# A hybrid convolution and gated-linear-attention layer on Trainium2: one of eight convolution blocks summed by taps on VectorE, all float32 weights cast by their DMA into 22 slots, bfloat16 copies stored over five tiles, all transposes on TensorE

## The chip, the cores and the metric

The kernel runs on all 8 cores of one Trainium2 chip, each core on its own 4096 of the 32768 tokens (two sequences of 2048), with no exchange between cores. The metric is the device time of one execution in microseconds, taken from the slowest core.

## The reference

`x` is (16, 2048, 1024) in float32. One layer:

```
h = rms_norm(x, norm_g)
c_val, c_gate, c_z, q, k, v, g_lr, g_r, m_conv, m_gla = split(h @ w_in)
# branch A
u = c_val * sigmoid(c_gate)
u = depthwise causal conv, 31 taps, 1024 channels (u) + conv_b
y_conv = (silu(layer_norm(u)) * silu(c_z)) @ w_conv_out
# branch B
log_a = log_sigmoid(g_lr @ gate_w2 + gate_b) / 16
o = gated linear attention, 4 heads (q, k: 128, v: 256 wide)
y_gla = (rms_norm(o, gla_norm_g) * silu(g_r)) @ w_gla_out
# merge
x = x + (sigmoid(m_conv) * y_conv + sigmoid(m_gla) * y_gla) @ w_out
return rms_norm(x, final_g)
```

The weights come in float32; the kernel multiplies in bfloat16.

## The kernel before, in words

**Tiles.** A core works through 8 tiles of 512 tokens. Within a tile the order on TensorE is: 8 pairs of GLU projections (gate and value, `glu`), values (`values`), the 31-tap convolution of 8 blocks of 128 channels (`conv`), queries and keys, the output gate (`wide`), the attention chunks with the 16 projections for `c_z` and `m_conv` as fillers between them, the merge (conv out, merge gate, GLA out, for each of 8 column blocks), and the output projection. Every engine has a program written out by hand in that order, and waits on semaphores; nothing is scheduled at run time.

**Convolution.** The GLU result of a block (`u[:, c]`) is copied by 4 DMAs into `u4`, four shifted copies on 4 partition groups (`shift`, L1358 to L1365), so that the 31 taps of a block are 32 matmuls with 32 columns of weights each, four at a time side by side in the array (L421). The weights of a block are built on VectorE in tile 0 (`conv_weights`, L885) and stored. ScalarE evicts each block twice: scaled with bias into `U1` (L767) and squared into `HP` (L776). VectorE casts `U1` into `HP` (L959). `conv_sums` (L434) adds both over the channels on TensorE, for two blocks at a time. The last of these sums, for blocks 6 and 7, comes behind the first query projection; the means, GpSimd's subtraction (L1276), VectorE's scaling (L976) and ScalarE's Silu (L700) hang on it.

**Weights.** 96 units of 128 x 1024 make up one tile's weights. All are read anew in each tile, into a ring of `NB` = 16 slots (`wn`), in the order of their use. The class `Weights` plans the ring: which slot, whether a load is `fresh` (float32, from the input) or from the bfloat16 copy `w_b` in HBM, and in which tile a unit is stored there (`stored_in`). GpSimd issues the fresh loads, whose DMA casts (`fetch`, L1165), SyncE all others (`load_weights`, L1325) and the stores (`store_weights`, L1349). Fresh loads per tile: 88, 56 and 37 in tiles 0, 1, 2; stores 40, 19 and 37. The 8 GLA-out units of tile 0 are an exception: SyncE loads them as float32 into `wf`, and VectorE (L875) or ScalarE (L636) cast them with `gla_norm_g` folded in (`casts`). A load waits until the slot's last user is done and its store has landed. GpSimd runs 14 units ahead of the unit it is at, SyncE 16.

**Transposes.** Three tensors need one: the normed input (`hb` to `hT`, 4 per tile, for the next tile), the keys (`ks` to `kts`, per chunk of 128 tokens) and the attention output (`on` to `agla`, 4 per tile). Before a switch they go over TensorE and a ScalarE eviction (L366 with L651, L461 with L714, L496 with L694), after it over SyncE's transposing DMAs: keys and output from tile `XBAR` = 3 on, the input for tile `XBAR_X` = 4 on.

**Output.** `U1` also takes the residual (`load_residual`, waits for `d_cz`), the sum and the norm; it is stored from there, and a tile's convolution evictions wait for the store of the tile before.

## Time and profile before

| | us |
|---|---|
| median of 3 runs | 1511.94 (1510.97 to 1512.93) |
| profiled execution, its own time | 1507.56 |
| its span, first to last instruction, slowest core (core 0) | 1506.0 |
| spans of the 8 cores | 1495.5 to 1506.0 |
| TensorE matmuls busy | 1439.4 (96%) |
| VectorE busy | 695.7 (46%) |
| ScalarE busy | 618.8 (41%) |
| GpSimd busy | 458.5 (30%) |

The profiled execution took 1.6 us more than its span, and 4.4 us less than the median. Busy times are unions, so a group of matmuls that overlap counts once. In the rows further down, PE is TensorE's matmuls, PEld its weight loads, DVE VectorE, ACT ScalarE, POOL GpSimd, SP SyncE; "q" behind a name is its queue of DMA issues. `<-` in a tile name means "written from", behind a number or in brackets it names what ended a wait.

### The profile page before, as it was taken

Reading aid. Unit: us, or ns where it says so; the run is one execution under the profiler, and the core shown is the slowest. Engines: PE = TensorE matmul, PEld = TensorE weight load, DVE = VectorE, ACT = ScalarE, POOL = GpSimd, SP = SyncE. Lnnn points to the kernel's source line nnn. Section 1 sums busy time; section 2 is a strip of 40 time slices with the busy share of each in tenths; the row PEclk is TensorE's granted clock in tenths of the full one; section 3 lists DMA queues with packets and bytes.
Section 4 is the critical chain, followed back from the end, with each engine's and each line's share of the span. In section 5 each row is a group of like instructions: output and inputs, shape, how many; then the busy total and the mean of one; then the engine's idle time right before and its main releaser. Section 6 shows DMA issues by size and latency. Waiting matters only on the chain.

```text
span 1506.0 us, 27903 instructions; the slowest of 8 cores (1495.5 to 1506.0 us)
## 1 busy us (share of the span) xinstructions
PE 1439.4 (96%) x8720; PEld 677.6 (45%) x8720; DVE 695.7 (46%) x1050; ACT 618.8 (41%) x1089; POOL 458.5 (30%) x649
## 2 busy tenths in 40 slices
PE   3988989999899999999999999999999999999997
PEld 1433534445444454444444454444544444444543
DVE  2535535364253653535535454435535355354533
ACT  2434534455234552445333453325424453334521
POOL 5026441254421544104331232203331043212313
PEclk9998999999999999999999999999999999999999
DMA  9996999969989799895968669595786759686571
GB/s 209 270 228 100 219 226 299 232 117 210 235 272 257 184 236 234 284 298 148 254 187 288 194 179 282 153 317 146 218 246 228 240 157 244 190 295 190 153 225 64
DMA packets 223230, 327.88 MB, mean 218 GB/s; under 512 B 67952, under 2 KB 100848, under 8 KB 223088
## 3 DMA queue, kind: packets, MB, share of 16 engines
q1 hardware_dynamic: 198176, 280.73, 61.1%
q0 software_dynamic: 24912, 45.36, 19.2%
q8 instruction: 76, 1.25, 0.3%
q14 instruction: 66, 0.54, 0.1%
...
## 4 chain that ended last, share of the span: by engine, by line
PE 82%; DMA 7%; issue 3%; POOL 2%; SPq 2%; ACT 1%; DVE 1%; POOLq 0%; DVEq 0%; ACTq 0%
PE ps_pb L352 45%; PE ps_pb L401 13%; PE ps_pb L534 7%; PE ps_pb L421 7%; PE ps_pb L515 6%; DMA sb_wn<-w 4%; DMA w_b<-sb_wn 2%; SPq L1365 1%; DMA sb_U<-x 1%; PE ps_pb L477 1%; PE ps_pb L486 1%; PE ps_pb L474 1%; POOL sb_U L1276 1%; POOL sb_wn L1165 1%; SPq L1349 1%
## 5 line engine op out<-in xcount | busy, mean ns | idle before, releaser
L352 PE MATMUL ps_pb<-sb_hT,sb_wn 128*128 128x512 bf16 x3072 | 693.7, 380 | 8.1 <-DMA sb_wn<-w 6.6
L352 PEld LDWEIGHTS ps_pb<-sb_hT,sb_wn 128*128 128x128 bf16 x3072 | 297.3, 98 | 361.7 <-issue 21.2
L401 PE MATMUL ps_pb<-sb_wn,sb_hT 128*128 128x512 bf16 x1024 | 231.6, 385 | 12.4 <-DMA sb_wn<-w 6.1
L1276 POOL TENSOR_TENSOR sb_U<-sb_U,sb_FP 128x512 f32<-128x512 f32 x64 | 91.9, 1455 | 289.3 <-DVE sb_FP L967 288.8
L401 PEld LDWEIGHTS ps_pb<-sb_wn,sb_hT 128*128 128x128 bf16 x1024 | 100.1, 99 | 137.9 <-issue 23.5
L1165 POOL DMA_DIRECT2D sb_wn<-w x173 | 95.8, 563 | 170.6 <-PE ps_pb L401 68.9
L515 PE MATMUL ps_pb<-sb_big,sb_wn 128*128 128x512 bf16 x512 | 122.6, 383 | 9.7 <-DMA sb_wn<-w 9.7
L1238 POOL TENSOR_TENSOR sb_yb<-sb_FP 128x512 bf16<-128x512 f32 x64 | 81.1, 1269 | 156.2 <-DVE sb_FP L1046 156.2
L1224 POOL TENSOR_SCALAR sb_Rbf<-sb_Tst,sb_gar 128x256 bf16<-128x256 f32 x128 | 75.3, 604 | 162.0 <-DVE sb_Tst L1014 161.9
L352 PE MATMUL ps_pb<-sb_big,sb_wn 128*128 128x512 bf16 x512 | 120.0, 383 | 2.3 <-DVE sb_wn L875 2.1
L421 PE MATMUL ps_pb<-sb_big,sb_wn 128*32 128x512 bf16 x2048 | 116.4, 380 | 0.0
L534 PE MATMUL ps_pb<-sb_wn,sb_yb 128*128 128x512 bf16 x512 | 113.0, 379 | 0.0
L821 ACT ACTIVATE sb_FP<-ps_pb 128x512 f32<-128x512 f32 x64 | 38.0, 594 | 156.5 <-PE ps_pb L352 156.5
L743 ACT ACTIVATE sb_FP<-ps_pb 128x512 f32<-128x512 f32 x64 | 38.1, 597 | 140.8 <-PE ps_pb L352 140.7
L895 DVE SCALAR_TENSOR_TENSOR sb_hb<-sb_xa,sb_ssx,sb_Gn 128x1024 bf16<-128x1024 f32 x30 | 38.5, 1285 | 118.9 <-POOL sb_ssx L1211 115.5
L908 DVE SCALAR_TENSOR_TENSOR sb_u<-sb_FP,ps_pb 128x512 bf16<-128x512 f32 x64 | 43.8, 685 | 102.3 <-PE ps_pb L352 91.8
L976 DVE TENSOR_TENSOR sb_U<-sb_U,sb_FP 128x512 f32<-128x512 f32 x64 | 84.0, 1350 | 10.6 <-POOL sb_U L1276 10.6
L1014 DVE SCALAR_TENSOR_TENSOR sb_Tst<-sb_Tst,sb_gar,ps_pb 128x256 f32<-128x256 f32 x128 | 53.0, 477 | 74.5 <-PE ps_pb L486 74.5
L1046 DVE SCALAR_TENSOR_TENSOR sb_FP<-sb_FP,ps_pb 128x512 f32<-128x512 f32 x64 | 43.9, 686 | 84.3 <-PE ps_pb L352 84.2
L515 PEld LDWEIGHTS ps_pb<-sb_big,sb_wn 128*128 128x128 bf16 x512 | 49.6, 98 | 68.2 <-issue 12.0
L421 PEld LDWEIGHTS ps_pb<-sb_big,sb_wn 128*32 128x32 bf16 x2048 | 56.1, 97 | 52.1 <-issue 5.3
L352 PEld LDWEIGHTS ps_pb<-sb_big,sb_wn 128*128 128x128 bf16 x512 | 50.2, 98 | 64.1 <-issue 4.8
...
## 6 DMA issues: line engine op xcount, KB each, us to landing
...
sb_big<-sb_u SPq DMA_DIRECT2D x256, 135.0 KB, 3.7
...
```

The costliest lines, as they stand in the source:

```text
L352: i = e.matmul(pb[b][:], lhsT=wap[:, kc * 128:(kc + 1) * 128], rhs=src[:, kc, :], start=(kc == 0), stop=(kc == 7))
L401: i = e.matmul(pb[b][:], lhsT=hT[:, t % 2, kc, s * 128:(s + 1) * 128], rhs=wap[:, (kc % 2) * 512:(kc % 2) * 512 + 512], start=(kc == 0), s ...
L421: i = e.matmul(pb[b][32 * g:32 * g + 32, :], lhsT=wap[:, g * 256 + j * 32:g * 256 + j * 32 + 32], rhs=u4[:, c, g, 4 * j:4 * j + 512], star ...
L515: i = e.matmul(pb[b][:], lhsT=wap[:, kc * 128:(kc + 1) * 128], rhs=aconv[:, kc, :], start=(kc == 0), stop=(kc == 7))
L534: i = e.matmul(pb[b][:], lhsT=yb[:, kc, s * 128:(s + 1) * 128], rhs=wap[:, (kc % 2) * 512:(kc % 2) * 512 + 512], start=(kc == 0), stop=(kc ...
L976: e.tensor_tensor(out=U1[:, c, :], in0=U1[:, c, :], in1=FP[:, RS, :], op=ALU.mult).then_inc(d_lm, 1)
L1014: e.scalar_tensor_tensor(out=Tst[:, h, :], in0=Tst[:, h, :], scalar=gar[:, h, s:s + 1], in1=pb[2 + h // 2][:, (h % 2) * 256:(h % 2) * 256 ...
L1046: e.scalar_tensor_tensor(out=FP[:, c % 4, :], in0=FP[:, c % 4, :], scalar=1.0, in1=pb[b][:], op0=ALU.add, op1=ALU.mult).then_inc(d_wgo, 1)
L1165: e.dma_start(out=slot(g), in_=w_f[g % N_U]).then_inc(s_wq[W.slot[g]], 16)
L1224: e.tensor_scalar(out=Rbf[:, j % 2, h, :], in0=Tst[:, h, :], scalar1=gar[:, h, s:s + 1], scalar2=1.0, op0=ALU.mult, op1=ALU.mult).then_inc ...
L1238: e.tensor_tensor(out=yb[:, c, :], in0=FP[:, 4 + c % 4, :], in1=FP[:, c % 4, :], op=ALU.add).then_inc(g_yb, 1)
L1276: e.tensor_tensor(out=U1[:, c, :], in0=U1[:, c, :], in1=FP[:, MU, :], op=ALU.subtract).then_inc(g_ln, 1)
```

## The change

One block of channels, the last, leaves TensorE's convolution. Its GLU comes first (the GLU units are packed so that `u[:, 0]` is that block and `u[:, c + 1]` block c), and VectorE sums its 31 taps in float32 in two accumulators `acc`, 32 instructions per tile, spread over the GLU (11), value (10) and convolution (11) stages. ScalarE evicts that block last, from `acc`. The ring gets 22 slots, of which the built convolution weights of tile 0 take none: they are built in `U1` and stored from there, and in tile 0 ScalarE's evictions into `U1` wait for those stores. `wf`, `casts` and the staged loads go; `gla_norm_g` is applied in the eviction of the transposed attention output, now two instructions. All fresh loads go through GpSimd, which runs 20 ahead and has four more places to issue them. Fresh loads per tile become 88, 48, 40, 28, 12; stores 40 and the 7 convolution units, then 8, 12, 16, 12. No transpose goes over a DMA.

```diff
-XBAR = 3
-XBAR_X = 4
-NB = 16
-NS = 3
-LEAD = 3
+NB = 22
+N_PE = 7
-TE = 3
+TE = 5
...
-    return (1, 2, 2)[LATE.index(u) % 3] if u in LATE else 0
+    return (0, 3, 2, 4, 0, 3, 2, 1, 0, 3, 4, 2, 0, 3, 4, 1)[u % 16] if u >= U_Q(0) else 0
+GLU_TAPS = (0, 1, 1, 1, 2, 2, 2, 2)
+VALUE_TAPS = (1, 1, 1, 1, 1, 2, 1, 2)
+CONV_TAPS = (2, 2, 2, 2, 2, 1, 0, 0)
...
+        acc = big[:, 15232:17280].bitcast(F32).rearrange("p (k t) -> p k t", k=2)
...
             def scores(t, s):
-                if t >= XBAR:
-                    return
                 open_bank(6, a_kt, nth(t, 4, s))
...
-                for c in range(8):
+                for c in range(N_PE):
                     conv(t, c)
                     if c in (2, 4, 6):
                         conv_sums(t, c // 2 - 1)
...
-                    if more and t + 1 < XBAR_X and 2 <= c < 6:
+                    if more and 2 <= c < 6:
                         x_transposes(t + 1, c - 2)
...
             def o_evict(t, s):
+                for k in range(2):
+                    i = e.activation(out=av[:, :, k, :], in_=ov[:, :, k, :], func=AF.Copy, scale=pp[:, 24 + k:25 + k])
...
                 for c in range(8):
-                    q.wait_ge(p_cm, nth(t, 8, c))
+                    if c < N_PE:
+                        q.wait_ge(p_cm, nth(t, N_PE, c))
+                        summed = pb[conv_bank(c)][:]
+                    else:
+                        q.wait_ge(d_tp, nth(t, 32, 31))
+                        summed = acc[:, 0, :]
                     if t > 0:
                         q.wait_ge(s_out[c // 2], 16 * t)
+                    else:
+                        q.wait_ge(s_cs[c // 4], 16 * (4, N_PE - 4)[c // 4])
...
+            def taps_of(t, first, count):
+                for k in range(first, first + count):
+                    q.wait_ge(d_u, nth(t, 8, 0))
+                    if t > 0:
+                        q.wait_ge(a_cs, nth(t - 1, 8, 7))
+                    if k < 2:
+                        e.tensor_scalar(out=acc[:, k, :], in0=u[:, 0, k:k + 512], scalar1=tapd[:, k:k + 1],
+                                        scalar2=1.0, op0=ALU.mult, op1=ALU.mult).then_inc(d_tp, 1)
+                    elif k < KTAPS:
+                        q.wait_ge(d_tp, nth(t, 32, k - 2))
+                        e.scalar_tensor_tensor(out=acc[:, k % 2, :], in0=u[:, 0, k:k + 512],
+                                               scalar=tapd[:, k:k + 1], in1=acc[:, k % 2, :],
+                                               op0=ALU.mult, op1=ALU.add).then_inc(d_tp, 1)
+                    else:
+                        q.wait_ge(d_tp, nth(t, 32, 30))
+                        e.tensor_tensor(out=acc[:, 0, :], in0=acc[:, 0, :], in1=acc[:, 1, :],
+                                        op=ALU.add).then_inc(d_tp, 1)
...
                 for c in range(8):
-                    casts(t, U_CONV(c))
                     conv_cast(t, c)
+                    taps_of(t, sum(GLU_TAPS) + sum(VALUE_TAPS) + sum(CONV_TAPS[:c]), CONV_TAPS[c])
...
             (GpSimd)
-            fetch(0, 0)
+            fetch(0, 0, NB)
...
+                for i in range(0, 8, 2):
+                    fetch(t, U_GR(0) + i)
                 for s in range(4):
                     if s < 3:
                         state_bf16(t, s + 1)
...
             (SyncE)
+            def store_conv(c):
+                q.wait_ge(d_bc, c + 1)
+                e.dma_start(out=w_b[U_CONV(c)], in_=conv_rows(c)).then_inc(s_cs[c // 4], 16)
...
-                for uid in range(U_V(0), U_CZ(0)):
+                for uid in range(U_V(0), U_CONV(0)):
                     load_weights(t, uid)
-                    if uid == U_GR(0):
-                        k_transpose(t)
+                if t == 0:
+                    for c in range(N_PE):
+                        store_conv(c)
+                for uid in range(U_CONV(0), U_CZ(0)):
+                    load_weights(t, uid)
```

## Rows read from the trace of the kernel before

**Rows 1.** Windows, by tile: length, busy us of each engine, granted clock, DMA share, GB/s
```profile
0.00:241.60 241.60, 197.42 (x1181) 91.66 (x1182) 105.73 (x147) 101.67 (x167) 95.25 (x160) 0.96 0.96 212
130.00:150.00 20.00, 20.00 (x104) 9.90 (x103) 5.93 (x13) 10.02 (x23) 6.89 (x13) 0.88 0.27 37
241.60:432.90 191.30, 183.19 (x1138) 87.04 (x1136) 87.39 (x130) 82.00 (x143) 73.89 (x114) 0.99 0.92 216
432.90:617.40 184.50, 180.89 (x1138) 86.89 (x1136) 85.67 (x130) 81.85 (x143) 63.39 (x95) 1.00 0.89 236
617.40:793.20 175.80, 175.80 (x1057) 82.51 (x1056) 83.42 (x130) 72.36 (x131) 45.70 (x60) 1.00 0.77 233
...
1320.90:1506.00 185.10, 174.37 (x1045) 81.89 (x1042) 83.56 (x130) 63.60 (x119) 45.50 (x53) 0.98 0.60 187
```
**Rows 2.** Waits of TensorE in tile 1: total us, times, longest
```profile
PE ps_pb L515 <- DMA sb_wn<-w: 4.2, 2, 4.0
...
PE ps_pb L401 <- ACT sb_sgr L707: 1.4, 1, 1.4
```
**Rows 3.** Timeline of TensorE: transposes of keys (L461) and of the output (L496)
```profile
343.19 0.39 PE L461 MATMUL ps_pb<-sb_identb,sb_ks 128*128 128x128 bf16 x4
343.41 1.89 PE L352 MATMUL ps_pb<-sb_hT,sb_wn 128*128 128x512 bf16 x8
345.14 0.61 PE L496 MATMUL ps_pb<-sb_identb,sb_big 128*128 128x128 bf16 x8
345.58 0.59 PE L352 MATMUL ps_pb<-sb_hT,sb_wn 128*128 128x512 bf16 x2
```
**Rows 4.** Timeline, end of tile 4's convolution, TensorE and ScalarE
```profile
847.38 0.40 PE L434 MATMUL ps_pb<-sb_sgr,sb_onesb 128*32 128x512 bf16 x4
847.64 1.91 PE L421 MATMUL ps_pb<-sb_big,sb_wn 128*32 128x512 bf16 x32
849.48 1.90 PE L352 MATMUL ps_pb<-sb_hT,sb_wn 128*128 128x512 bf16 x8
851.31 0.40 PE L434 MATMUL ps_pb<-sb_sgr,sb_onesb 128*32 128x512 bf16 x4
...
847.69 0.69 ACT L767 ACTIVATE sb_U<-ps_pb,sb_pp 128x512 f32<-128x512 f32 x1 [0.52 <-PE ps_pb L421]
848.27 0.68 ACT L776 ACTIVATE sb_sgr<-ps_pb,sb_pp 128x512 bf16<-128x512 f32 x1
```
**Rows 5.** Groups by line, VectorE and ScalarE: busy us, mean ns, idle before
```profile
L694 ACT ACTIVATE sb_big<-ps_pb 128x1024 bf16<-128x1024 bf16 x12 | 12.2, 1018 | 0.0
L914 DVE TENSOR_TENSOR_SCAN sb_FP<-sb_scanm,sb_FP 128x512 f32<-128x512 bf16 x32 | 39.0, 1218 | 0.0
L908 DVE SCALAR_TENSOR_TENSOR sb_u<-sb_FP,ps_pb 128x512 bf16<-128x512 f32 x64 | 43.8, 685 | 102.3 <-PE ps_pb L352 91.8 <-ACT sb_FP L743 9.3 <-issue 1.2
L1059 DVE SCALAR_TENSOR_TENSOR sb_U<-sb_U,sb_ssx,sb_Gf 128x1024 f32<-128x1024 f32 x32 | 40.9, 1282 | 12.7 <-POOL sb_ssx L1247 12.4 <-issue 0.3
L959 DVE CAST sb_sgr<-sb_U 128x512 bf16<-128x512 f32 x64 | 27.4, 428 | 106.6 <-ACT sb_U L767 106.6
```
**Rows 6.** One line of VectorE (L976): duration ns min/median/max
```profile
L976 DVE TENSOR_TENSOR sb_U<-sb_U,sb_FP x64: 676/1152/5551, 113.5 to 1398.5; 128x512 f32<-128x512 f32 x64
```
**Rows 7.** DMA queues, 30 to 130 us: packets, MB, share of 16 engines (q0 casts)
```profile
q0 software_dynamic: 5375, 9.79, 63.5%
q1 hardware_dynamic: 9155, 13.22, 42.5%
```
**Rows 8.** Timeline of tile 0: GpSimd's subtraction and wait, SyncE's stores
```profile
112.06 1.26 POOL L1276 TENSOR_TENSOR sb_U<-sb_U,sb_FP 128x512 f32<-128x512 f32 x1
...
142.87 2.34 POOL L1224 TENSOR_SCALAR sb_Rbf<-sb_Tst,sb_gar 128x256 bf16<-128x256 f32 x4 [13.93 <-DVE sb_Tst L1014]
...
77.58 16.50 SPq L1349 DMA_DIRECT2D w_b<-sb_wn  x14
```
**Rows 9.** Stores of the whole span: us from issue to landing
```profile
DMA to landing us min/median/max: 2.1/4.6/21.2
```

More of the change, by code:

```diff
@@ L73, in __init__ @@
         n = n_tiles * N_U
-        self.n = n
+        self.built = [g < N_U and is_conv(g) for g in range(n)]
+        self.seq = [g for g in range(n) if not self.built[g] and g % N_U != U_CONV(N_PE)]
+        self.n = len(self.seq)
+        self.early = len([g for g in self.seq if g < EARLY])
         self.fresh = [g < EARLY and not is_conv(g % N_U) and stored_in(g % N_U) >= g // N_U for g in range(n)]
-        self.built = [g < N_U and is_conv(g) for g in range(n)]
-        self.slot = [g % NB for g in range(n)]
-        self.keep = [g < EARLY and stored_in(g % N_U) == g // N_U for g in range(n)]
-        self.stage, self.stage_use, self.engine, self.cast = {}, {}, {}, {}
+        self.keep = [g < EARLY and not is_conv(g % N_U) and stored_in(g % N_U) == g // N_U for g in range(n)]
+        self.slot = {}
         self.land, self.store_no, self.stores_before, self.prev = {}, {}, {}, {}
-        casts = {"D": 0, "A": 0}
         landed, stored, last = {}, {}, {}
-        staged = []
-        for g in range(n):
-            sl = self.slot[g]
+        for i, g in enumerate(self.seq):
+            sl = self.slot[g] = i % NB
             self.prev[g] = last.get(sl)
@@ L88, in __init__, with at @@
             last[sl] = g
-            if self.fresh[g] and is_gla(g % N_U):
-                k = len(staged)
-                self.stage[g], self.stage_use[g] = k % NS, k // NS + 1
-                self.engine[g] = "A" if k % 2 else "D"
-                casts[self.engine[g]] += 1
-                self.cast[g] = casts[self.engine[g]]
-                staged.append(g)
-            elif not self.built[g]:
-                way = (sl, self.fresh[g])
-                landed[way] = landed.get(way, 0) + 1
-                self.land[g] = landed[way]
+            way = (sl, self.fresh[g])
+            self.land[g] = landed[way] = landed.get(way, 0) + 1
             if self.keep[g]:
                 stored[sl] = self.store_no[g] = len(self.store_no)
-        self.staged = staged
-        self.stored_at = {g % N_U: g for g in range(n) if self.keep[g]}
+        self.stored_at = {g % N_U: g for g in self.seq if self.keep[g]}
+    def at(self, t, uid):
+        g = t * N_U + uid
+        return g if g < 0 else len([x for x in self.seq[:g] if x < g])
 class Queue:
@@ L618, in scalar_program @@
             next_bank = turn.next
-            turn_cast = {"next": 0}
-            def casts(t, uid):
-                while turn_cast["next"] < len(W.staged) and W.staged[turn_cast["next"]] <= t * N_U + uid + LEAD:
-                    g = W.staged[turn_cast["next"]]
-                    turn_cast["next"] += 1
-                    if W.engine[g] != "A":
-                        continue
-                    if W.prev[g] is not None:
-                        q.wait_ge(*unit_done(W.prev[g] // N_U, W.prev[g] % N_U))
-                    if W.stores_before[g] is not None:
-                        q.wait_ge(*store_done(W.stores_before[g]))
-                    q.wait_ge(s_wf[W.stage[g]], 16 * W.stage_use[g])
-                    q.wait_ge(c_pp, 16)
-                    for k in range(2):
-                        i = e.activation(out=by_half(slot(g), k), in_=by_half(wf[:, W.stage[g], :], k), func=AF.Copy,
-                                         scale=pp[:, 24 + k:25 + k])
-                    i.then_inc(a_wc, 1)
             def x_squares(t, s):
@@ L755, in scalar_program @@
                     for s in range(4):
-                        casts(t, U_V(half) + s)
                         if half == 1 and s % 2 == 1:
@@ L832, in scalar_program @@
                 next_bank()
-                casts(t, U_WO(0))
                 if more:
@@ L943, in values @@
                         b = value_bank(4 * half + s)
-                        casts(t, U_V(half) + s)
-                        if t == 0:
+                        if t == 0 and 4 * half + s < N_PE:
                             conv_weights(4 * half + s)
```

222 lines of the change are left out of this document (60 added, 162 removed).

## The prediction

> **What bounds the kernel now.** I read the windows by tile first [rows 1]. The reader should see two regimes. Tile 3 stands for four like it (3 to 6, 175.8 or 175.9 us): TensorE is busy for the whole window at granted clock 1.00, so they take exactly what its instructions take, and no other engine or DMA counts (DMA share 0.77). Tile 7 has the same work and a tail. Tiles 0 to 2 are longer, 241.6, 191.3 and 184.5 us, at DMA shares 0.96, 0.92 and 0.89. Next, TensorE's waits: in tile 1 it waits mostly for float32 weights [rows 2]. Tiles 0 to 2 also have the transposes on TensorE. So removing TensorE work counts everywhere, adding it counts where it is full, and the supply of weights counts in tiles 0 to 2 alone.
>
> **TensorE's own work.** The block that leaves took from 847.64 to 849.38 or so, 8 steps of 0.217: 1.74 us [rows 4]. Over 8 tiles that is -13.9.
> The transposes: four of keys hold the next projection back by 343.41 - 343.19 = 0.22, eight of the output by 345.58 - 345.14 = 0.44 [rows 3]; eight of the input have the same shape, so also 0.44. Keys move in 5 tiles, 4 groups each: 20 x 0.22 = 4.4. Outputs: 20 x 0.44 = 8.8. Inputs, for tiles 4 to 7: 16 x 0.44 = 7.0. Sum +20.2. The net is **+6.3**; per full tile it is +4.4 - 1.74 = +2.7, and the DMA transposes that go were hidden under a full TensorE and give nothing back.
> The Trainium skill (TensorE: Matmul & The Clock Gate, Part 4) has a transpose at about 275 ns in one kernel's context. By that the 368 added ones would be 101 us, not 20. The trace disagrees: the instruction is shown as 0.22 us long, but eight in a row cost 0.44 together [rows 3].
>
> **The last channel sum.** ScalarE evicts in order, and the summed block is last. Before, it starts on block 6 at 847.69, 0.31 behind the sums on TensorE, squares at 848.27, and has TensorE's whole block 7 (1.74) to get ahead [rows 4]. Now block 7 follows at once: with 0.58 per instruction its eviction starts at 848.86, its square at 849.45, ending at 850.13. TensorE has then only one query projection ahead of the sum that needs both and is there at 847.38 + 0.26 + 1.83 = 849.47. It stands for at least 0.66 and with the semaphores some 0.8 us, in each tile. Lower bound 0 (if another order hid it), upper 1.7 (VectorE's cast of 0.43 [rows 5] and a slower eviction from SBUF). I take 0.8 x 8 = **+6.4**. What is behind the sum (means, GpSimd's subtraction) shifts with it, no more.
>
> **The taps.** None is in the trace. The nearest row is L1059, same operation with two SBUF inputs, 1282 ns for 1024 columns: 0.64 for 512, +22 us of VectorE per tile, from 83 to 105 of 176 [rows 1, 5]. In the GLU stage a step of TensorE is 3.45 us, and VectorE holds at most 0.69 + 1.22 + 0.64 with a scan, less with two taps; in the value stage 1.73, against 0.69 + 0.64; in the convolution 1.8, against 0.43 + 1.28 = 1.71 [rows 5]. It fits, narrowly in the last, and the accumulation is over after block 5. I cost it at 0. The cover is thin: if a tap took L976's median of 1.15 [rows 6], 5 steps would each be 0.9 late, 4.6 per tile, 37 in all. Its durations reach from 0.68 to 5.55 us, and it runs in the one stage in which GpSimd works through its subtractions L1276 beside it. In the stages of the taps GpSimd only issues DMAs and copies the halo. So my value is the first end, and the other stays a rival. What the Trainium skill says (SBUF — State Buffer, Who interferes with whom) would make this rival bite only where GpSimd reads SBUF; L1059, at 1282 for twice the columns, does not speak against it; a run with taps would test it.
> ScalarE gets 16 evictions more in a late tile, at no more than 1.02 each [rows 5], at most 16 us; at 72 of 176 busy [rows 1] and with tiles 1 and 2 carrying most of them without a TensorE wait on one, 0. What hides them are the fillers between the chunks.
>
> **The supply of weights, tiles 1 and 2.** Prices: 63.5 us of all 16 engines for 5375 packets, 144 each, so 37 casts: 1.70 us per cast. The other queue: 42.5 us for 13.22 MB, 3.2 us per MB, so 0.84 for a bfloat16 unit, load or store [rows 7]; 6.3 MB of input, residual and output 20; the shifts 4.3 MB 14. Tile 1 before: 56 casts 95, 40 loads 34, 19 stores 16, 34: 179 us in 180 of TensorE work. Tile 2: 63 + 50 + 31 + 34 = 178. Both are at the limit, as their shares say. After: tile 1 48 casts 82, 47 loads 39, 8 stores 7, 32: 160; tile 2 68 + 46 + 10 + 32 = 156; tile 3 48 + 56 + 13 + 32 = 149; tile 4 132. All below 178.6, what TensorE needs in a tile now (175.9 + 2.7), and 22 slots carry a dense stretch. Before, tile 1 stood 191.3 - 180.3 = 11.0 above its work with transposes, tile 2 4.2. Of that 1.4 is ScalarE's lateness behind GpSimd's interleaved issues [rows 2], which the change leaves; I leave 1 in each tile. **-13.2**. Tiles 3 and 4 now have such issues too: +0.5 each, **+1**.
>
> **Tile 0.** DMA work to its end. Before: 88 float32 units 150, 40 stores 34, input, constants and residual 27, shifts 14, some prefetch: 231 of 241.6. In addition there is a hole: from 130 to 150 us the share is 0.27 [rows 1]; GpSimd is 13.9 us in a wait for the state [rows 8] with only 14 units ahead. After: the stores are 47 (+6), the shifts 2 less, the deeper prefetch 4 more; the hole goes, since GpSimd has issued 20 ahead: -15. That would be -7. By TensorE's own path: the conv weights now stand in U1, and ScalarE's first eviction waits for their stores. SyncE issued the last 14 stores from 77.6 to 94.1 [rows 8]; new ones go out near 83 and land 10 to 21 later [rows 9], near 97, 15 us later than the evictions start now. The sums end near 105 rather than 93. Against it, GpSimd no longer sits in its issues till 112.06 [rows 8], waiting for stores of the slots; its subtraction can start near 110. The output gate then ends near 133 rather than 137, and 100 us of TensorE work follow: 233 to 235. Both ways say about **-7.6** (234). Bounds: TensorE unhindered, 28 us of start and 190 of work with a slow clock at first, 220 (-21); the stores at their latest on top of no gain from the hole, +6.
>
> **Sum.** 6.3 + 6.4 + 0 - 13.2 + 1 - 7.6 = -7.1. On the profiled execution: 1507.6 to 1500.5. The median shown is 4.4 above that execution, so 1511.9 - 7.1 = **1504.8**. A difference under 0.2%, 3 us, can hardly be told from none in this kernel.
>
> **Rivals.**
> 1. *The supply is free altogether.* Tile 0 reaches its TensorE bound: -21 in place of -7.6, 1491. For it: the hole and the store waits both go. Against: the work of the DMA engines is not less. 0.17.
> 2. *ScalarE's order costs nothing*, the sum of blocks 6 and 7 waits for nobody: 1498. Against it speaks the eviction's own spacing. 0.08.
> 3. *Slower: the casts still come too late in dense stretches.* 35 more casts in all (35 x 0.86 = 30 us more DMA time) and 47 stores in tile 0. Place: the merge of tiles 0 to 2. If tiles 1 and 2 give back only 3 and tile 0 only 2, the sum is 13.7 - 5 = +8.7, 1521. It decides as soon as less than 13.7 of the 20.8 is recovered. For it: the wait of tile 1 is one long one of 4.0, a burst rather than a mean [rows 2]. Against: the DMA sums of tiles 1 and 2 fall by 20. 0.22.
> 4. *VectorE becomes late in the convolution*, a tap at L976's price: +37, 1542. 0.05.
> 5. *The transposes do not overlap*: 368 x 0.22 = 81 in place of 20, +61 on the forecast, 1566. The rows speak against it. The Trainium skill's Part 4 is the rule behind it; with its figure it would be 1586. 0.01.
> Forecast: 0.45, with a range of its own of 1497 to 1512. The rest is what I don't see.
>
> **The numbers.** Faster by over 3 us: 0.36 of the forecast, rivals 1 and 2, 0.59 after rounding for what I don't see. Within 3 us: the forecast's upper edge and part of rival 3, 0.18. Slower: most of rival 3, 4 and 5, 0.23. The range goes to 1490 for rival 1 and to 1520 for half of rival 3.
>
> **What would show it.** Tiles 5 and 6 of 179.4 us each: 178.6 of work and one TensorE wait of 0.8 before the last L434, on ScalarE's square or VectorE's cast. Taps of 0.64 to 0.69 each, and no TensorE wait that leads to them. Tiles 1 and 2 at 180 to 182, with waits on float32 weights under 1. In tile 0 no stretch with DMA share under 0.8, convolution evictions waiting for the weight stores, and an end near 234. I am wrong if tiles 5 and 6 are over 181 (taps), if tile 1 is over 185 (supply), or if tile 0 ends past 242.

## The result and the profile after

| | before | after |
|---|---|---|
| median, us | 1512.43 (4 runs, 1510.97 to 1513.0) | 1534.62 (4 runs, 1533.26 to 1535.16) |
| profiled execution, its own time | 1507.56 | 1533.26 |
| VectorE busy | 695.7 | 852.5 |
| TensorE busy | 1439.4 | 1430.4 |

The ratio is 1.0147 (95% interval 1.0129 to 1.0164). The change makes the kernel 22 us slower; the forecast was 7 us faster, and the range ended at 1520. (Some executions of every program are disturbed and take some per cent more; the times of the runs further down are those of the undisturbed ones.) The page of after begins like this (engine rows as in the table before, with instruction counts):

```profile
span 1531.3 us, 28476 instructions; the slowest of 8 cores (1519.3 to 1531.3 us)
PE 1430.4 (93%) x8689; PEld 691.7 (45%) x8832; DVE 852.5 (56%) x1297; ACT 665.2 (43%) x1169; POOL 479.1 (31%) x692
```

The windows by tile of after, in the columns of [rows 1]: tile 0, a stretch inside it, then tiles 1, 2, 3, 4, 5 and 7:

```profile
0.00:263.50 263.50, 189.23 (x1131) 90.62 (x1150) 117.93 (x170) 96.88 (x163) 98.94 (x168) 0.92 0.92 197
90.00:110.00 20.00, 0.00 (x0) 0.00 (x0) 0.00 (x0) 0.00 (x0) 4.24 (x8) 0.50 1.07 274
263.50:444.30 180.80, 177.77 (x1088) 86.22 (x1104) 106.51 (x162) 83.30 (x147) 70.01 (x106) 1.00 0.86 209
444.30:624.60 180.30, 177.73 (x1088) 86.15 (x1104) 106.22 (x162) 82.94 (x147) 65.33 (x98) 1.00 0.85 213
624.60:806.70 182.10, 178.26 (x1088) 86.14 (x1104) 106.48 (x162) 82.88 (x147) 58.78 (x88) 1.00 0.80 217
806.70:986.50 179.80, 177.72 (x1088) 86.25 (x1104) 104.06 (x162) 82.76 (x147) 50.50 (x70) 1.00 0.74 214
986.50:1165.90 179.40, 177.61 (x1088) 86.17 (x1104) 103.71 (x162) 83.13 (x147) 45.05 (x58) 1.00 0.61 197
...
1345.30:1531.30 186.00, 174.33 (x1043) 83.87 (x1058) 103.79 (x162) 70.14 (x131) 45.53 (x53) 0.98 0.50 164
```

Set against [rows 1], tile 0 is 21.9 us longer (263.5 for 241.6), tiles 1 and 2 are 10.5 and 4.2 shorter, tile 3 is 6.3 longer, tiles 4 to 6 about 3.6 each. So one tile holds the loss, and the other seven together are within 5 us of before. In the second row TensorE, VectorE and ScalarE do nothing at all for 20 us of tile 0, while the DMA engines are full. TensorE's waits of the whole span (total us, times, longest) name what it stood for:

```profile
PE ps_pb L406 <- DVE sb_sgr L893: 40.0, 2, 39.8
PE ps_pb L338 <- DVE sb_hb L806: 14.4, 1, 14.4
PE ps_pb L338 <- ACT sb_hT L596: 8.8, 3, 6.3
PE ps_pb L406 <- ACT sb_sgr L720: 5.5, 8, 0.7
PE ps_pb L373 <- ACT sb_sgr L651: 5.1, 5, 1.9
PE ps_pb L373 <- DVE sb_vT L881: 2.8, 4, 1.4
PE ps_pb L499 <- DMA sb_wn<-w: 2.6, 2, 1.8
```

One wait of 39.8 us, of the first channel sum (L406, L434 before) for VectorE's cast. VectorE is not the cause: it waits for ScalarE's eviction, and that for a DMA. ScalarE's timeline, then TensorE's, in tile 0:

```profile
120.13 0.69 ACT L711 ACTIVATE sb_U<-ps_pb,sb_pp 128x512 f32<-128x512 f32 x1 [41.25 <-DMA w_b<-sb_U]
```

```profile
78.11 5.36 PE L393 MATMUL ps_pb<-sb_big,sb_U 128*32 128x512 bf16 x96
123.32 0.62 PE L406 MATMUL ps_pb<-sb_sgr,sb_onesb 128*32 128x512 bf16 x4 [39.84 <-DVE sb_sgr L893]
```

ScalarE, idle for 41.25 us, waits for the store of the convolution weights out of `U1`: the wait that the change added. SyncE's queue in the same stretch shows why that store is late:

```profile
62.03 7.40 SPq L1281 DMA_DIRECT2D sb_big<-sb_u  x4
...
72.10 10.01 SPq L1281 DMA_DIRECT2D sb_big<-sb_u  x4
...
92.02 6.06 SPq L1261 DMA_DIRECT2D w_b<-sb_wn  x7
98.19 7.99 SPq L1265 DMA_DIRECT2D w_b<-sb_U  x7
```

The seven stores (L1265) are issued from 98.2 to 106.2, behind the shifts (L1281), four of which take 7.4 and 10.0 us to issue, and behind the stores of the weight ring. The first four, which ScalarE's first eviction waits for, have landed by 120.1. No semaphore holds SyncE between 55 us and these stores; its issues themselves are slow. The DMA queues from 30 to 100 us, of before and then of after (packets, MB, share of 16 engines), show what fills the engines:

```profile
q0 software_dynamic: 3204, 5.84, 53.8%
q1 hardware_dynamic: 8528, 11.56, 52.2%
```

```profile
q0 software_dynamic: 4375, 7.97, 70.9%
q1 hardware_dynamic: 6502, 8.39, 36.6%
```

GpSimd's casts take 70.9% of the engines where they took 53.8%, and SyncE's queue falls from 52.2 to 36.6%. (The two shares add up to over 100%; this count is not exact at its upper end.) A packet of q0 takes 70 x 16 x 0.709 / 4375 = 0.18 us, one of q1 0.063. The Trainium skill (DMA: Bandwidth & Descriptors, Queues, rings and completion order) says that each DMA engine takes turns between the queues it has work for, a packet from each. By that, as an estimate, two queues that always have work would stand at 0.18 : 0.063, or 74% for the casts. (The profile counts 144 packets for a DMA of either queue, so by whole DMAs the ratio is the same.) The trace agrees as far as it goes: the share moved to 71%, and the packet counts from 3204 : 8528 towards each other. That it is the casts which slow SyncE's issues is tried in e12.

### The profile page after: what moved, and what is told of

The parts are those of the page before. It is cut to its first block, busy times and chain, and to the rows that moved or that the text cites. A ratio compares the mean times of both kernels' runs of the same rounds, so it can differ in the third digit from the quotient of the medians.

```text
span 1531.3 us, 28476 instructions; the slowest of 8 cores (1519.3 to 1531.3 us)
## 1 busy us (share of the span) xinstructions
PE 1430.4 (93%) x8689; PEld 691.7 (45%) x8832; DVE 852.5 (56%) x1297; ACT 665.2 (43%) x1169; POOL 479.1 (31%) x692
## 4 chain that ended last, share of the span: by engine, by line
PE 82%; DMA 4%; SPq 4%; issue 3%; ACT 3%; DVE 2%; POOL 2%; POOLq 0%; DVEq 0%; ACTq 0%
PE ps_pb L324 45%; PE ps_pb L373 11%; PE ps_pb L480 6%; PE ps_pb L499 6%; PE ps_pb L393 6%; SPq L1281 2%; DMA sb_wn<-w 2%; DVE sb_U L910 1%; SPq L1261 1%; DMA w_b<-sb_U 1%; DMA sb_U<-x 1%; PE ps_pb L444 1%; PE ps_pb L447 1%; PE ps_pb L461 1%; PE ps_pb L338 1%
## 5 line engine op out<-in xcount | busy, mean ns | idle before, releaser
L373 PE MATMUL ps_pb<-sb_wn,sb_hT 128*128 128x512 bf16 x1001 | 225.3, 379 | 10.3 <-ACT sb_sgr L651 5.1
L1085 POOL DMA_DIRECT2D sb_wn<-w x216 | 119.9, 565 | 296.0 <-PE ps_pb L324 78.3
L836 DVE SCALAR_TENSOR_TENSOR sb_big<-sb_u,sb_tapd,sb_big 128x512 f32<-128x512 bf16 x232 | 164.0, 743 | 0.0
L373 PEld LDWEIGHTS ps_pb<-sb_wn,sb_hT 128*128 128x128 bf16 x1024 | 99.2, 98 | 130.3 <-issue 13.7
L1197 POOL TENSOR_TENSOR sb_U<-sb_U,sb_FP 128x512 f32<-128x512 f32 x64 | 88.2, 1400 | 176.4 <-DVE sb_FP L901 175.9
L480 PE MATMUL ps_pb<-sb_big,sb_wn 128*128 128x512 bf16 x488 | 118.5, 379 | 1.3
L324 PE MATMUL ps_pb<-sb_big,sb_wn 128*128 128x512 bf16 x504 | 117.9, 379 | 0.4
L393 PE MATMUL ps_pb<-sb_big,sb_wn 128*32 128x512 bf16 x1568 | 88.5, 379 | 0.0
L986 DVE SCALAR_TENSOR_TENSOR sb_U<-ps_pb,sb_U 128x512 f32<-128x512 f32 x64 | 43.4, 689 | 72.3 <-PE ps_pb L499 72.3
L958 DVE SCALAR_TENSOR_TENSOR sb_big<-ps_pb,sb_sso,sb_sgr 128x256 bf16<-128x256 f32 x128 | 53.1, 477 | 53.8 <-POOL sb_sso L1153 52.0
L499 PEld LDWEIGHTS ps_pb<-sb_wn,sb_yb 128*128 128x128 bf16 x512 | 49.4, 98 | 64.8 <-issue 6.7
```

What stands on the lines that cost most here:

```text
L324: i = e.matmul(pb[b][:], lhsT=wap[:, kc * 128:(kc + 1) * 128], rhs=src[:, kc, :], start=(kc == 0), stop=(kc == 7))
L373: i = e.matmul(pb[b][:], lhsT=hT[:, t % 2, kc, s * 128:(s + 1) * 128], rhs=wap[:, (kc % 2) * 512:(kc % 2) * 512 + 512], start=(kc == 0), s ...
L393: i = e.matmul(pb[b][32 * g:32 * g + 32, :], lhsT=wap[:, g * 256 + j * 32:g * 256 + j * 32 + 32], rhs=u4[:, c, g, 4 * j:4 * j + 512], star ...
L480: i = e.matmul(pb[b][:], lhsT=wap[:, kc * 128:(kc + 1) * 128], rhs=aconv[:, kc, :], start=(kc == 0), stop=(kc == 7))
L499: i = e.matmul(pb[b][:], lhsT=yb[:, kc, s * 128:(s + 1) * 128], rhs=wap[:, (kc % 2) * 512:(kc % 2) * 512 + 512], start=(kc == 0), stop=(kc ...
L836: e.scalar_tensor_tensor(out=acc[:, k % 2, :], in0=u[:, 0, k:k + 512], scalar=tapd[:, k:k + 1], in1=acc[:, k % 2, :], op0=ALU.mult, op1=AL ...
```

## The experiments

All are edits of the kernel after and compared with the kernel before. "Tile 0" and the like are the median over the 8 cores (from one last output projection to the next); before has 235.4, 190.8, 185.3, then 175.9; after 259.1, 180.8, 180.4, 181.9, 179.8, 179.4.

| | tile 0 | median, us | ratio (interval) |
|---|---|---|---|
| e1 stores by ScalarE | 240.4 | 1514.03 | 1.0014 (1.0003 to 1.0024) |
| e2 own rows | 237.3 | 1512.28 | 0.9998 (0.9988 to 1.0009) |
| e3 order | 261.4 | 1533.64 | 1.0136 (1.0107 to 1.0165) |
| e4 DMA transposes | 261.3 | 1529.57 | 1.0115 (1.0087 to 1.0144) |
| e5 lead 14 | 237.6 | 1512.51 | 1.0006 (0.9991 to 1.0021) |
| e6 three tiles | 237.3 | 1516.62 | 1.0024 (1.0005 to 1.0043) |
| e7 sixteen slots | 237.6 | 1536.34 | 1.0157 (1.0133 to 1.0181) |
| e8 order and DMA | 238.8 | 1499.25 | 0.9915 (0.9891 to 0.9939) |
| e9 shifts by ScalarE | 253.6 | 1525.95 | 1.0097 (1.0082 to 1.0111) |
| e10 three, order, DMA | 237.2 | 1499.11 | 0.9925 (0.9905 to 0.9945) |
| e11 eight blocks | 246.2 | 1524.60 | 1.0094 (1.0076 to 1.0111) |
| e12 half casts | 220.5 | 1491.72 | |
| e13 early build | 239.6 | 1512.93 | 1.0006 (0.9997 to 1.0015) |
| e14 all and early build | 237.6 | 1500.22 | 0.9920 (0.9892 to 0.9947) |

The cores of one run differ in tile 0: from 251.4 to 263.5 us in after and from 233.1 to 242.6 in e2, and by 0.3 at most in the later tiles of these two. A difference of 2 or 3 us between two medians of tile 0 says little.

### e1: the seven stores leave SyncE's queue

```diff
             (ScalarE, before its convolution evictions of tile 0)
+                if t == 0:
+                    for c in range(N_PE):
+                        q.wait_ge(d_bc, c + 1)
+                        e.dma_start(out=w_b[U_CONV(c)], in_=conv_rows(c)).then_inc(s_cs[c // 4], 16)
             (SyncE)
-                if t == 0:
-                    for c in range(N_PE):
-                        store_conv(c)
```

> The changed kernel, with the 7 stores of the built convolution weights issued by ScalarE as soon as each is built, no longer by SyncE behind its other stores. Theory A: in the changed kernel TensorE stands 39.8 us in tile 0 because ScalarE's first convolution eviction waits for these stores, and they are late because SyncE issues them only from 98.2 to 106.2 us, behind stores that wait for landings of float32 weights. Then they go out from about 70 to 84, land 11 to 18 later, evictions start near 100 instead of 120, tile 0 is 15 to 20 shorter and the time 1516 to 1520. Rival B: tile 0 is bound by the float32 supply behind a queue 22 deep, and the wait only covers it: the stores land as late as before or TensorE waits for weights instead, 1530 to 1536.

1514.03. ScalarE's timeline in tile 0:

```profile
76.86 4.85 ACTq L703 DMA_DIRECT2D w_b<-sb_U  x7
...
91.38 0.69 ACT L715 ACTIVATE sb_U<-ps_pb,sb_pp 128x512 f32<-128x512 f32 x1 [13.99 <-DMA w_b<-sb_U]
```

The same wait is there, of 14.0 instead of 41.25 us, and TensorE's wait at the first sums is 12.6 for 39.8. The stores moved from 98.2 to 76.9, and that alone brought 18.7 us in tile 0 and 20.6 in the median, as theory A had it (15 to 20 us in tile 0). What it says of stores that wait for landings is not so: SyncE's issues are slow without a wait (above). Of the 28.8 us by which the evictions start earlier, 21.3 are SyncE's turn, and 7.4 the way from the first issue to the landing (14.5 for 21.9).

### e2: the convolution weights get rows of their own

```diff
-            return U1[:, c, :].bitcast(BF16)
+            if c < 4:
+                return hT[:, 1].rearrange("p c t -> p (c t)")[:, c * 1024:(c + 1) * 1024]
+            return yb[:].rearrange("p c t -> p (c t)")[:, (c - 4) * 1024:(c - 3) * 1024]
...
             (convolution evictions)
-                    else:
-                        q.wait_ge(s_cs[c // 4], 16 * (4, N_PE - 4)[c // 4])
```

The waits for the stores move to the first later writers of `hT[:, 1]` and `yb`.

> The changed kernel, with the built convolution weights of tile 0 in memory that nobody needs before the attention and merge stages (half of the normed input's double buffer, and yb), so that no convolution eviction waits for a store. Theory A: the wait of 39.8 us goes, the evictions start near 80, tile 0 is at 228 to 236 instead of 263 (core 4), the time 1500 to 1508. Rival B: TensorE waits for float32 weights in the query, gate and merge stages instead; tile 0 stays above 250, the time above 1520.

1512.28, ratio 0.9998: the whole loss goes, 21.8 us in tile 0, and no more than the loss, so the time misses the 1500 to 1508 of theory A. TensorE's waits up to 245 us, without those at the start that both kernels have:

```profile
PE ps_pb L395 <- DMA sb_big<-sb_u: 7.0, 2, 3.7
PE ps_pb L375 <- ACT sb_sgr L657: 6.2, 1, 6.2
PE ps_pb L408 <- DVE sb_sgr L897: 4.2, 1, 4.2
PE ps_pb L375 <- DVE sb_vT L885: 2.8, 4, 1.4
```

Behind the long wait there are others: the convolution for its shifts (7.0), the output gate's banks for ScalarE (6.2), which waits for GpSimd's subtractions, and GpSimd stands in one of its interleaved issues for a store:

```profile
131.25 0.62 POOL L1089 DMA_DIRECT2D sb_wn<-w  x1 [6.09 <-DMA w_b<-sb_wn]
```

Tile 0 is then 237.3 (241.6 on core 4, where 228 to 236 was expected). The windows of e2, slowest core, tile 0 and the stretch of the former hole:

```profile
0.00:242.60 242.60, 194.76 (x1149) 91.45 (x1150) 116.74 (x170) 97.44 (x163) 99.06 (x168) 0.97 0.99 213
...
130.00:150.00 20.00, 13.79 (x63) 6.31 (x62) 6.44 (x7) 8.47 (x18) 8.29 (x11) 0.83 1.02 195
```

The hole of [rows 1], 0.27, is filled (1.02), and the DMA engines now work 0.99 x 242.6 = 240 us of the tile. Before it was 0.96 x 241.6 = 232. What was gained in the hole went into 8 us more of DMA work. In after itself the hole stays, with 0.38 from 130 to 150 us: TensorE's long wait only moved it.

### e12 and e13: is tile 0 of e2 bound by the DMA engines?

e12 is e2, and each casting DMA moves only half of its unit. The kernel leaves out the other half of all float32 weights (zeros in their place).

```diff
-    e.dma_start(out=slot(g), in_=w_f[g % N_U])
+    e.dma_start(out=slot(g)[:, 0:512], in_=w_f[g % N_U][:, 0:512])
```

> As e2_own_rows, but every casting load moves only columns 0 to 511 of its 1024, the other half of the slots being set to zero once at the start; all instructions of TensorE stay. It leaves out half of the float32 weights, so its output is not the reference's. Theory K (the DMA engines' work bounds tile 0): 88 casts at half of 1.7 us are 75 us less; tile 0 falls from 237 to 215 to 225, which is what TensorE's own path with VectorE late in the value stage takes. Theory L (TensorE's own path and its order bound it): tile 0 stays within 4 of 237. Later tiles have no supply wait to lose: unchanged within 2.

Tile 0 falls from 237.3 to 220.5; in the window of the slowest core the DMA share is 0.85:

```profile
0.00:221.00 221.00, 189.55 (x1149) 90.42 (x1150) 124.48 (x171) 96.92 (x163) 104.11 (x168) 0.99 0.85 184
```

The same run shows what sets SyncE's pace. From 30 to 100 us the casts take 46.4% of the engines here and SyncE's queue 54.6%, against 71.5 and 37.0% in e2. The issues of the shifts (duration ns minimum, median, maximum) in e2 and then in e12:

```profile
L1285 SPq DMA_DIRECT2D sb_big<-sb_u x28: 530/672/3716, 39.2 to 89.9; - x28
```

```profile
L1287 SPq DMA_DIRECT2D sb_big<-sb_u x28: 535/615/979, 35.8 to 68.4; - x28
```

And the first four stores of the convolution weights, again in e2 and in e12:

```profile
96.89 5.28 SPq L1269 DMA_DIRECT2D w_b<-sb_hT  x4
```

```profile
72.93 3.64 SPq L1271 DMA_DIRECT2D w_b<-sb_hT  x4
```

With half of the casts' work gone no issue of a shift is slow any more, and SyncE is at these stores 24.0 us earlier. So it is the casts that slow SyncE.

e13 is e2 with the convolution weights built in the first four GLU steps, two in each, and not in the value stage, so that they are ready for their stores early.

```diff
             (VectorE, GLU steps)
+                    if t == 0 and c < 4:
+                        for k in range(2 * c, min(2 * c + 2, N_PE)):
+                            conv_weights(k)
             (VectorE, value stage)
-                        if t == 0 and 4 * half + s < N_PE:
-                            conv_weights(4 * half + s)
```

> As e2_own_rows, with the 7 convolution weights of tile 0 built on VectorE in the first four GLU steps, when it is idle, not in the value stage. VectorE's lateness (2.8 us at the values, 4.2 at the first channel sum) goes in either theory. Theory K: the DMA engines have the same work, so TensorE waits for shifts or weights instead: tile 0 at 235 to 238, time 1510 to 1513. Theory L: tile 0 falls by 6 to 7, 1504 to 1507.

Tile 0 is 239.6 and the median 1512.93, as theory K had it. The wait for the shifts grows from 7.0 to 15.3 us:

```profile
PE ps_pb L395 <- DMA sb_big<-sb_u: 15.3, 4, 7.3
```

VectorE's waits of e2 (4.2 and 2.8 us) shrink to 1.4, and the tile is no shorter. Moving work forward only makes a transfer late; taking transfers away helps. Tile 0 of e2 is bound by the work of its DMA engines, and with less of it falls to the 220 that the prediction named as TensorE's own.

### e5 and e9: the order of the transfers in tile 0

e5 is e2 with GpSimd 14 units ahead in tile 0's GLU stage, as before, instead of 20.

```diff
-            fetch(0, 0, NB)
+            fetch(0, 0, 14)
...
+                    if t == 0 and c > 0:
+                        q.wait_ge(p_cv, c)
-                    fetch(t, U_CV(c))
+                    fetch(t, U_CV(c), 14 if t == 0 else NB - 2)
```

> As e2_own_rows, and in the GLU stage of tile 0 GpSimd runs 14 units ahead of TensorE rather than as far as the 22 slots let it (it waits for each value projection). Theory E: in e2 tile 0 is still 242.6 because SyncE's shifts and stores of tile 0 stand behind a deep queue of casts: four shifts take 7 to 9 us to issue, TensorE stands 7.0 us for the shifted copies and GpSimd 6.1 for a store. With fewer casts outstanding the shift wait goes under 2 us, the tile to 232 to 237, the time 1502 to 1507. Rival F: the DMA engines have the same work either way, so the casts come later by what the shifts gain, and TensorE waits for weights instead: tile 0 and the time unchanged, 1510 to 1514.

1512.51, as rival F had it, and the casts' share from 30 to 100 us stays at 70.4%. The lead is not what crowds SyncE. With 16 slots (e7, below) the share was 61.3%, so the slots are part of it, which would fit GpSimd being held less often, though this was not tried by itself.

e9 is e2, and ScalarE issues tile 0's shifts, each after the GLU step that it belongs to.

```diff
+            def shift_0(c):
+                q.wait_ge(g_hs, 1)
+                q.wait_ge(d_u, c + 2)
+                for g in range(4):
+                    e.dma_start(out=u4[g::4, c, :, 0:540], in_=u[:, c + 1, g:g + 540]).then_inc(s_u4[c], 16)
...
             (SyncE)
-                    if c > 1:
+                    if c > 1 and t > 0:
                         shift(t, c - 2)
...
```

> As e2_own_rows, and the shifts of tile 0 are issued by ScalarE right behind the GLU result, not by SyncE behind its stores. Theory H (head of the line): TensorE's 7 to 11 us for the shifted copies in tile 0 come from SyncE's stores that stand ahead of them and wait for float32 weights; the wait goes, tile 0 is 5 to 9 shorter, 1504 to 1508. Rival I (the DMA engines are full of casts): issued earlier, the shifts still land late, or the supply makes TensorE wait elsewhere; tile 0 unchanged within 2, 1511 to 1514.

1525.95, 13.7 worse than e2, outside what either reading expected. ScalarE's timeline:

```profile
65.19 10.87 ACTq L677 DMA_DIRECT2D sb_big<-sb_u  x4
...
76.23 19.66 ACTq L677 DMA_DIRECT2D sb_big<-sb_u  x8
96.06 1.91 ACT L708 ACTIVATE sb_FP<-sb_FP 128x2048 f32<-128x2048 f32 x1 [19.30 <-issue]
```

Four issues take 10.9 us and eight 19.7 here too. The issuing engine is held, whichever it is, and ScalarE has arithmetic behind its issues where SyncE has none: its exponentials are 19.3 us late. e1 got away with it, since ScalarE had nothing to do at 77 us.

### e3, e4: the steady tiles' terms, one by one

e3: ScalarE evicts the tapped block before blocks 5 and 6, with the taps finished earlier.

```diff
-GLU_TAPS = (0, 1, 1, 1, 2, 2, 2, 2)
-CONV_TAPS = (2, 2, 2, 2, 2, 1, 0, 0)
+ORD = (0, 1, 2, 3, 4, 7, 5, 6)
+GLU_TAPS = (0, 1, 2, 2, 3, 3, 2, 2)
+CONV_TAPS = (2, 2, 2, 1, 0, 0, 0, 0)
...
-                for c in range(8):
+                for c in ORD:
```

> The changed kernel, with the VectorE-summed block evicted and cast between blocks 4 and 5 rather than last (its taps come somewhat earlier: 15 in the GLU stage, 10 in values, 7 in the convolution). Theory A: TensorE's wait of 0.7 us before the last channel sum in each of 8 tiles (5.5 us in all) is ScalarE's two extra instructions behind block 6; it goes to 0.1 or less, full tiles fall from 179.4 to 178.7, time lower by 4 to 6: 1529 to 1531. Rival C: the wait comes from VectorE, which the earlier taps make later; no change or a new wait in the GLU stage, 1534 or more.

The wait at the sums falls from 5.5 in total [the waits of after, above] to 2.4:

```profile
PE ps_pb L408 <- ACT sb_sgr L722: 2.4, 8, 0.3
```

Each steady tile is 0.4 shorter (179.0 for 179.4), where 0.7 was expected; the medians cannot be told apart, and 1533.64 misses the 1529 to 1531 of theory A, with a tile 0 of 261.4 for 259.1. A wait of 0.3 per tile is left.

e4: keys from tile 3 on and the input for tile 4 on go over SyncE's transposing DMAs again; the attention output stays on TensorE.

```diff
+XBAR = 3
+XBAR_X = 4
...
+                e.dma_start_transpose(out=hT[:, t % 2, :, s * 128:(s + 1) * 128], in_=hb[:, s % 2, :]).then_inc(s_xt[s % 2], 16)
...
+                e.dma_start_transpose(out=kts.rearrange("p h s t -> p (h s) t"),
+                                      in_=ks[:].rearrange("p h t -> p (h t)")).then_inc(s_kt, 16)
```

> The changed kernel, with the transposes of the input for tiles 4 to 7 and of the keys in tiles 3 to 7 back on SyncE's transposing DMAs (those of the attention output stay on TensorE). Theory A: each group of eight costs TensorE 0.44 us and each group of four 0.22, nothing hides them: 16 x 0.44 + 20 x 0.22 = 11.4 us less, tiles 5 and 6 at 176.8, time 1523. Rival D: the DMA rings of tiles 3 and 4, which now also carry casts and stores, delay the transposes, and TensorE waits for them: tiles 3 and 4 not shorter, time 1527 to 1534.

Tiles 5 and 6 fall from 179.4 to 176.7: 2.7 for 4 groups of keys and 4 of the input, which the prediction had at 4 x 0.22 + 4 x 0.44 = 2.64. Tile 4 falls from 179.8 to 177.5. Tile 3 gains nothing (182.3 for 181.9), as rival D had it. A new wait appears there:

```profile
PE ps_pb L333 <- DVE sb_FP L989: 3.7, 2, 3.2
```

The likely reason is that this tile's DMA engines still carry casts: in e10, further down, the same transposes stand in a tile 3 without casts, and it takes 176.3.

### e6 and e7: what freed tiles 1 and 2, the spread or the slots?

e6 is e2 with the plan of before for which units are kept as copies and when (`TE` = 3, casts in tiles 0 to 2 alone), and 22 slots. e7 is e2 with 16 slots, and the spread of after.

```diff
 (e6)
-TE = 5
+TE = 3
...
-    return (0, 3, 2, 4, 0, 3, 2, 1, 0, 3, 4, 2, 0, 3, 4, 1)[u % 16] if u >= U_Q(0) else 0
+    late = [v for v in range(U_Q(0), N_U) if not (64 <= v < 88 and G_ORDER[v - 64][0] == "go")]
+    return (1, 2, 2)[late.index(u) % 3] if u in late else 0
 (e7)
-NB = 22
+NB = 16
```

> As e2_own_rows, with the stores in three tiles in the pattern of the kernel before (181 fresh loads, none after tile 2; 22 slots kept). Theory A (the spread does it): tiles 1 and 2 have 178 us of DMA work each again, and go to 186 to 191 and 183 to 185; tile 3 falls from 181.9 to 179.4 and tile 4 from 179.8 to 179.4; time 1519 to 1524. Rival G (the slots do it): with 22 slots tiles 1 and 2 stay under 183, time 1509 to 1513.

> As e2_own_rows, with 16 slots rather than 22. Theory A (the spread of stores and casts frees tiles 1 and 2): they stay at 181 to 183, tile 0 changes by under 5 either way; time 1508 to 1517. Rival G (the slots do it): tiles 1 and 2 at 185 to 191, time 1520 or more.

e6: tiles 1 and 2 are 181.4 and 180.5, almost as with the spread (180.8, 180.4), and tile 3 is 2.4 shorter, since GpSimd's interleaved casts go from it. That is the median core. On core 5 of the profiled execution tile 1 was 188.5, with a wait for shifts in it that tile 1 of e2's slowest core does not have:

```profile
PE ps_pb L396 <- DMA sb_big<-sb_u: 5.4, 1, 5.4
```

The executions of e6 take from 1510.4 to 1521.4, those of e2 from 1511.0 to 1513.2. e7: tiles 1 to 4 are 183.2, 186.9, 186.8 and 183.6, and TensorE waits for weights again:

```profile
PE ps_pb L482 <- DMA sb_wn<-w: 14.4, 5, 3.5
```

Against before, the slots without the spread (e6) thus bring 9.4 and 4.8 us in tiles 1 and 2, the spread without the slots (e7) 7.6 in tile 1 and a loss of 1.6 in tile 2, with new losses in tiles 3 and 4. Of each of these, 1.0 and 0.7 are the block that leaves (e11 against e2, below). Tiles 1 to 4 together are 728 in before, 721 in e6, 741 in e7 and 723 in e2: with 22 slots the spread brings the median core nothing, and with 16 it moves the loss about. What it does bring is that no single core falls behind: e6's median is 4.3 us above e2's.

### e11: all eight blocks on TensorE again

e11 is e2 with `N_PE` = 8 and no taps.

```diff
-N_PE = 7
+N_PE = 8
-GLU_TAPS = (0, 1, 1, 1, 2, 2, 2, 2)
+GLU_TAPS = (0,) * 8
```

> As e2_own_rows, with all 8 convolution blocks on TensorE again and no taps on VectorE: the price of the taps by themselves. Theory A: each tile gets 1.74 for the block and loses the wait of 0.7 before the last sum: full tiles 180.4 to 180.5 instead of 179.4, the time 6 to 9 over e2, 1518 to 1521. Rival J: the taps' load on VectorE costs more than shows; then the time is at or under that of e2, 1512 or less.

1524.60, above the 1518 to 1521 that were expected. Tiles 5 and 6 are 180.3 for 179.4: the block's 1.74 less the 0.8 of the late sum, as predicted. Tile 0 is 8.9 longer than e2's, with TensorE waiting 11.0 for shifts and 11.0 for ScalarE at the gate's banks:

```profile
PE ps_pb L375 <- ACT sb_sgr L657: 11.0, 1, 11.0
PE ps_pb L395 <- DMA sb_big<-sb_u: 11.0, 4, 4.1
```

One block more is four shifts and a store more in the crowded stretch, and each of its last steps is later. Whether that is the whole of the 8.9 stays open. In this case then the taps are worth 12 us by the medians and 14 by the ratios, most of it in tile 0.

### e8, e10 and e14: the parts together

e8 is e2, e3's order and DMA transposes from tile 4 (keys) and 5 (input) on. e10 is e2 with e6's plan, e3's order and e4's transposes. e14 is e10 with e13's early build.

> e2_own_rows with the summed block evicted between blocks 4 and 5 (as e3), and with the transposes of keys from tile 4 and of the input for tiles 5 to 7 on SyncE's DMAs (e4 one tile later, past the busy tile 3). If the parts add: tile 4 178, tiles 5 and 6 at 176.4, tile 7 174.8, so -3.3 for the order and -7 to -8 for the transposes: 1501 to 1503. If they do not add (the DMAs' transposes make VectorE or GpSimd late): 1505 or more.

> 22 slots, own rows, stores over three tiles, the summed block between 4 and 5, and keys from tile 3 and input for tiles 4 to 7 transposed by DMA. Theory G (the slots free tiles 1 and 2, the five-tile spread only burdens tiles 3 and 4): tile 1 at 181, 2 at 180, 3 to 6 at 176.3 to 176.8: 5 below e8_order_dma, 1493 to 1497. If the spread is needed on the slowest core, as e6 with a tile 1 of 188.5 on one core lets one fear: 1499 to 1505.

> e10_three_order_dma with the early build of e13. Theory K: 1498 to 1501, as e10. Theory L: 1491 to 1495.

e8 takes 1499.25, e10 1499.11, e14 1500.22; their intervals overlap. In e8 tiles 4 to 6 are 176.8, 176.8 and 176.3, in e10 tiles 3 to 6 176.3, 176.3, 176.7 and 176.3. These tiles of e10 came as expected, and yet the run missed the 1493 to 1497 that were expected for it, and landed at the lower end of its other branch, 1499 to 1505, "if the spread is needed on the slowest core". The gain is there on the median core, 1491.0 us against e8's 1495.0, and not on the slowest, 1498.4 against 1497.9 (means over the executions). Core 7 of e10's trace has a tile 0 of 243.1 for a median of 237.2; core 7 of e14's takes 186.1 and 184.3 for tiles 1 and 2, for medians of 181.3 and 179.8, with 4.1 us of waiting for shifts. In e6, e10 and e14 all cores also end 11.9 us behind the last output projection, for 9.9 in e8; why stays open. The early build of e14 brings nothing, as theory K had it. e8, at 0.9915 (0.9891 to 0.9939), beats before by some 13 us and after by some 35, under the 1501 to 1503 that were expected.

## Why the prediction was wrong, step by step

**The step that failed** is in tile 0, "By TensorE's own path": "new ones go out near 83 and land 10 to 21 later [rows 9], near 97". They went out from 98.2 to 106.2, and the first four were there at 120.1, so the evictions began at 120.1 and not at 97, and TensorE stood for 39.8 us. Of these 23.1 us, 15.2 are the later first issue. The other 7.9 are mostly that the first four take 6.3 us to issue; the way of a single store, 10.4 to 20.8 us from issue to landing for those issued from 98 to 107 us, lay within my 10 to 21. I had moved the stores to their place in SyncE's program and taken the queue's old pace for the way there. But SyncE's pace is set by the share that the casts leave to it, 36.6% for 52.2%; e12, where they leave 54.6%, is at the stores at 72.9. e1 and e2 put a price on the wait: 21 and 22 us, where the prediction had bounded it at +6.

**The second term that was mis-sized** is "the hole goes [...]: -15". e2 has the stores out of the way and fills the hole, and its tile 0 is 242.6 and not 234 (slowest core). The 8 us more of DMA work were right: 6 - 2 + 4, and 240 - 232. The 15 did not come, and more work filled the hole. A share of 0.96 over 241.6 us [rows 1] leaves 0.04 x 241.6 = 9.7 to a mean of 1.00, because the dense stretches beside the hole stand above 1. As an estimate, 9.7 - 8 = 1.7 could come back. That 1.00 is the most for a whole tile is argued and not shown: e2 has 0.99 over tile 0, but 1.09 from 40 to 120 us. Its 0.77 from 150 to 180 us also misses the sign "no stretch with DMA share under 0.8". e12 shows the other side: with half the casts' work gone the tile is 220.5. The two terms together are 263.5 - 234 = 21 + 8.6.

**TensorE's own work** was right. Tiles 5 and 6 were to be 179.4 and are 179.4; tile 4 179.8. e4 returns the price of the transposes, 2.7 for 2.64. The rule of about 275 ns for a transpose (the Trainium skill, TensorE: Matmul & The Clock Gate, Part 4) is not what one costs here, where eight stand in a row behind other matmuls and take 0.44 us together [rows 3]: rival 5 fell.

**The last channel sum** was right in place and 1 us too dear: 8 waits of 0.69 are 5.5, for 6.4. The timeline at the end of tile 5's convolution, TensorE and then ScalarE, in answer to [rows 4]:

```profile
1041.23 1.67 PE L324 MATMUL ps_pb<-sb_hT,sb_wn 128*128 128x512 bf16 x7 [0.16 <-issue]
1043.64 0.40 PE L406 MATMUL ps_pb<-sb_sgr,sb_onesb 128*32 128x512 bf16 x4 [0.73 <-ACT sb_sgr L720]
```

```profile
1042.14 0.72 ACT L711 ACTIVATE sb_U<-sb_big,sb_pp 128x512 f32<-128x512 f32 x1
1042.75 0.72 ACT L720 ACTIVATE sb_sgr<-sb_big,sb_pp 128x512 bf16<-128x512 f32 x1
```

The two evictions of the tapped block come last, and the sum stands for the square. e3 removes about half of that. Rival 2 fell with it.

**The taps** cost nothing, as forecast, though the record of one is longer than the 0.64 to 0.69 that I read from L1059. The view of the one line (duration ns minimum, median, maximum), and three in a row in tile 3:

```profile
L836 DVE SCALAR_TENSOR_TENSOR sb_big<-sb_u,sb_tapd,sb_big x232: 723/744/754, 49.0 to 1398.0; 128x512 f32<-128x512 bf16 x116
```

```profile
661.64 2.07 DVE L836 SCALAR_TENSOR_TENSOR sb_big<-sb_u,sb_tapd,sb_big 128x512 f32<-128x512 bf16 x3
```

One is 0.744 us long, and 0.754 at most over 232, but the records overlap: three take 2.07, so a further one costs VectorE 0.66. TensorE waits for none. L976's spread, up to 5.55 us, does not appear on them, so rival 4 fell. The Trainium skill (SBUF — State Buffer, Who interferes with whom) has contention between VectorE and GpSimd only over a port pair that both share, and for an instruction of VectorE with two inputs in SBUF only against one of GpSimd that reads SBUF. GpSimd mostly issues DMAs beside the taps; the row agrees.

**Tiles 1 and 2** came at 180.8 and 180.3, in the forecast 180 to 182, for half of the reason that I gave. I derived -13.2 from the DMA work per tile, 179 and 178 us falling to 160 and 156, and named the 22 slots only as what carries a dense stretch. e6 leaves the casts where they were and keeps nearly the whole gain on the median core, e7 spreads them and ends tile 2 later than before. Where a burst is what TensorE waits for, the slots cover it, and the mean does not decide. The mean still shows on single cores, as core 5 of e6.

**Tile 3** was to be 179.9 and is 182.1: two waits of TensorE, of 1.1 for VectorE's keys (L922) and 0.9 for ScalarE (L651), come with casts that GpSimd now issues in this tile too; with e6's plan they go (179.5). The +0.5 was too small.

**The rivals.** Rival 3, slower by late supply of casts, had the sign and a time of 1521 near the measured one, but not the mechanism: the casts were early, and what they pushed back was late. It was to decide at less than 13.7 recovered of 20.8; tiles 1 and 2 gave back nearly 15, and tile 0 lost 22 by itself. No rival had the added wait as its place, though the prediction gave its bound as +6; tile 0 came at +21.9. Rival 1 fell as well: tile 0 reaches 220 only where the casts are halved (e12).
